# A two-layer SSD and HGRN2 trunk: the dt projection and its work moved ahead of the last gate block

**Trace summary.** The page is one execution under the profiler, slowest core; times in us unless marked ns, Lnnn a source line. Parts: engine busy times, 40 slices in busy tenths (PEclk is TensorE's granted clock), DMA queues, the critical chain, the costliest instruction groups (busy, mean ns, idle before and its releaser), DMA issues.

```text
span 2029.5 us, 29020 instructions
## 1 busy us (share of the span) xinstructions
PE 1979.6 (98%) x10636; PEld 1627.5 (80%) x10636; DVE 804.3 (40%) x1260; ACT 671.3 (33%) x907; POOL 843.4 (42%) x362
## 2 busy tenths in 40 slices
PE   7999999999989999999999999999999999999998
PEld 6888888877778888888888888888777788888887
DVE  7322211497786222221142222117978752222112
ACT  4322222343343332232232322224343332232222
POOL 3544454442223444445444444453322244444453
PEclk9999999999999999999999999999999899999999
DMA  3322333321112222233322223332211122223332
GB/s 139 122 93 93 99 95 96 99 71 62 53 58 88 84 98 98 94 95 95 103 92 96 99 94 96 96 98 84 68 60 53 54 87 98 93 97 97 97 94 92
DMA packets 55813, 181.63 MB, mean 89 GB/s; under 512 B 8368, under 2 KB 10416, under 8 KB 55728
## 3 DMA queue, kind: packets, MB, share of 16 engines
q1 hardware_dynamic: 55728, 180.52, 27.7%
HBM read 178.40 MB, written 2.10 MB: 89 GB/s over the span
## 4 chain that ended last, share of the span: by engine, by line
PE 83%; DVE 10%; issue 5%; ACT 2%; DMA 0%; DVEq 0%; SPq 0%; ACTq 0%
PE ps L1263 27%; PE ps L1264 26%; PE ps L1265 26%; DVE b L877 1%; DVE xs L909 1%; ACT th L510 1%; DVE lm L1063 1%; DVE g L856 1%; DVE w L972 0%; PE ps L1434 0%; DVE g L862 0%; PE ps L1483 0%; PE ps L1559 0%; PE ps L1278 0%; DVE b L869 0%
## 5 line engine op out<-in xcount | busy, mean ns | idle before, releaser
L437 POOL TENSOR_TENSOR wlo<-raw,whi 128x1024 fp32r<-128x1024 f32 x348 | 841.1, 2418 | 1175.2 <-ACT whi L470 610.7
L1263 PE MATMUL ps<-hhi,whi 128*128 128x512 f32 x1776 | 700.2, 394 | 11.1 <-DVE acb L895 7.7
L1265 PE MATMUL ps<-hhi,wlo 128*128 128x512 f32 x1776 | 694.5, 391 | 0.0
L1264 PE MATMUL ps<-hlo,whi 128*128 128x512 f32 x1776 | 694.3, 391 | 0.0
L1263 PEld LDWEIGHTS ps<-hhi,whi 128*128 128x128 f32 x1776 | 335.4, 189 | 87.8 <-issue 15.7
L1265 PEld LDWEIGHTS ps<-hhi,wlo 128*128 128x128 f32 x1776 | 335.1, 189 | 71.3 <-issue 0.4
L1264 PEld LDWEIGHTS ps<-hlo,whi 128*128 128x128 f32 x1776 | 335.5, 189 | 67.8
L470 ACT ACTIVATE whi<-raw 128x1024 fp32r<-128x1024 f32 x168 | 177.7, 1058 | 332.8 <-PE ps L1265 319.6
L1263 PE MATMUL ps<-ahi,whi 128*128 128x512 f32 x704 | 273.9, 389 | 0.0
L1264 PE MATMUL ps<-alo,whi 128*128 128x512 f32 x704 | 273.9, 389 | 0.0
L1265 PE MATMUL ps<-ahi,wlo 128*128 128x512 f32 x704 | 273.9, 389 | 0.0
(11 more groups left out here) (227 smaller groups left out, 1466.7 us busy)
## 6 DMA issues: line engine op xcount, KB each, us to landing
raw<-in_up SPq DMA_DIRECT2D x168, 512.0 KB, 3.2
raw<-in_mix SPq DMA_DIRECT2D x66, 512.0 KB, 3.3
raw<-in_dn SPq DMA_DIRECT2D x64, 448.0 KB, 3.3
raw<-in_dn SPq DMA_DIRECT2D x32, 512.0 KB, 3.5
raw<-in_lead SPq DMA_DIRECT2D x12, 512.0 KB, 3.3
stage<-in_x SPq DMA_DIRECT2D x4, 512.0 KB, 6.4
out<-stage SPq DMA_DIRECT2D x8, 256.0 KB, 2.7
raw<-in_mix SPq DMA_DIRECT2D x4, 256.0 KB, 2.5
```

What stands on the lines that cost most here:

```text
L437: pool.tensor_tensor(wlo[:, q, :], raw[:, q, :], whi[:, q, :].bitcast(F32), ALU.subtract).then_inc(split.sem, 1)
L1263: mm(dst, whi[:, q, s], mh, start=start, stop=False)
L1264: mm(dst, whi[:, q, s], ml, start=False, stop=False)
L1265: return mm(dst, wlo[:, q, s], mh, start=False, stop=stop)
```

**Timings so far.**

- time, median of 3 runs: 2031.18 us (2030.46 to 2033.74)
- profiled execution: time 2031.18 us, span 2029.5 us
- mean granted TensorE clock: 0.989
- TensorE (PE) busy: 1979.6 us, 98%
- VectorE (DVE) busy: 804.3 us, 40%
- ScalarE (ACT) busy: 671.3 us, 33%
- GpSimd (POOL) busy: 843.4 us, 42%
- shares of the chain that ended last: PE 83%, DVE 10%, issue 5%, ACT 2%

**Computes.**

```python
x = x + 0.5 * swiglu(rmsnorm(x, ffn1_norm), w_gate, w_up, w_down)
h = rmsnorm(x, mix_norm)
z, xbc, dt_raw, q_raw, f_raw, i_raw, g_raw = split(h @ w_in)
# SSD: 8 heads, chunks
dt = softplus(dt_raw + dt_bias)
A = -exp(a_log)
a_cum = cumsum(dt * A, axis=2)            # within a chunk
decay_end = exp(a_cum[:, :, -1:] - a_cum)
# HGRN2: 8 heads
f = lb + (1 - lb) * sigmoid(f_raw)
logf = log(f)
k = (1 - lb) * sigmoid(-f_raw)
b = cumsum(logf)                          # within a chunk of 16
qe_rel = silu(q) * exp(b - b_ref);  ke_rel = k * exp(b_ref - b)
kd = k * exp(b_last - b)
scores = mask(qe_rel @ ke_rel^T);  o = scores @ v + (q * exp(b)) @ s_prev
x = x + concat(y_ssd, y_hgrn2) @ w_out
x = x + 0.5 * swiglu(rmsnorm(x, ffn2_norm), ...)
```

**Change tried.** The dt block moves from the tenth place of the projection to the fourth, between f2 and f3; the values still follow q0. The gate of each f block is now done in one piece on VectorE, with the affine part of f that the logarithm did before, and stands one block later in the queue. VectorE does all work of pair 0's keys and tables, the dt sum and its split, and the distances and keys of pair 1 in one stretch ahead of the evacuation of q0. ScalarE takes the logarithm of dt with those of f, the exponentials of pair 1 ahead of the tanh of q0, and two of the weight copies behind it. The transposes of dt follow q1, the chunk ends follow B.

```diff
--- before.py
+++ after.py
@@ -37,8 +37,8 @@
 DN_PIECES = [(0, 8), (8, 15), (15, 22)]
 DN_BLOCKS = KD * len(DN_PIECES)
 
-PROJ = ([("f", 0), ("f", 1), ("f", 2), ("f", 3), ("q", 0)]
-        + [("q", 1), ("B", 0), ("q", 2), ("C", 0), ("dt", 0), ("q", 3), ("g", 0)]
+PROJ = ([("f", 0), ("f", 1), ("f", 2), ("dt", 0), ("f", 3)]
+        + [("q", 0), ("q", 1), ("B", 0), ("q", 2), ("C", 0), ("q", 3), ("g", 0)]
         + [(k, p) for p in range(NP) for k in ("xs", "z")]
         + [("g", 1), ("g", 2), ("g", 3)])
 NPROJ = len(PROJ)
@@ -50,7 +50,7 @@
 OUTS = [AT["B", 0], AT["C", 0], AT["g", 0], AT["z", 0]]
 
 
-VALUES_AFTER = 4
+VALUES_AFTER = 5
 VALUES = 4
 PBLOCKS = []
 for _n, (_kind, _) in enumerate(PROJ):
@@ -62,7 +62,7 @@
 def mix_row(n, k0=0):
 
     if n < 0:
-        return VALUES_AFTER + 1 + k0 // 2
+        return VALUES_AFTER + k0 // 2
     return n - (n > AT["dt", 0]) + VALUES * (n > VALUES_AFTER)
 
 
@@ -103,7 +103,7 @@
 
 TANHS = ([("q", 0), ("q", 1), ("cv", "B"), ("q", 2), ("cv", "C"), ("q", 3), ("g", 0)]
          + [x for p in range(NP) for x in (("cv", p), ("z", p))] + [("g", 1), ("g", 2), ("g", 3)])
-DVE_STEPS = 173
+DVE_STEPS = 177
 CONVS = ["B", "C", 0, 1, 2, 3]
 
 
@@ -587,12 +587,6 @@
                     ready(hg_y, p)
                     do(hg_high, ohi[:, p, :], b[:, p, :], ACT.Copy)
 
-                def gate_log(p):
-
-                    ready(f_gate, p)
-                    do(f_log, b[:, p, :], b[:, p, :], ACT.Ln, scale=par[:, OLB + p:OLB + p + 1],
-                       bias=par[:, LB + p:LB + p + 1])
-
                 def keep_up(n):
                     for i, (nn, _, _) in enumerate(PBLOCKS):
                         if nn == n:
@@ -606,27 +600,37 @@
                     if n == 2:
                         do(cleared, sm[:].rearrange("p a h t -> p (a h t)"),
                            keep16[:, 0:1].to_broadcast([P, 4 * T]), ACT.Copy)
+                    if kind == "dt":
+                        ready(dt_abs)
+                        do(dt_exp, acb[:], acb[:], ACT.Exp)
                     if n == AT["f", 3]:
                         for p in range(NP - 1):
-                            gate_log(p)
+                            ready(f_gate, p)
+                            do(f_log, b[:, p, :], b[:, p, :], ACT.Ln)
+                        ready(dt_exp)
+                        do(dt_log, acb[:], acb[:], ACT.Ln, bias=1.0)
                     if n == VALUES_AFTER:
-                        gate_log(NP - 1)
+                        ready(f_gate, NP - 1)
+                        do(f_log, b[:, NP - 1, :], b[:, NP - 1, :], ACT.Ln)
                         hi(VALUES0 + NS)
                         hg_exps(0)
                         ready(f_sum, NP - 1)
                         do(decay, dch[:].rearrange("p a j -> p (a j)"),
                            b[:].rearrange("p a t -> p (a t)")[:, CH - 1:NP * T:CH], ACT.Exp)
+                        hi(VALUES0 + 1 + NS)
+                        hg_exps(1)
                         plain_tanh("q", 0)
-                        for i in range(1, VALUES):
-                            hi(VALUES0 + i + NS)
+                        hi(VALUES0 + 2 + NS)
+                        hi(VALUES0 + 3 + NS)
                         values_copy()
                         keys_copy(0)
-                        hg_exps(1)
                     if kind == "q" and pr:
                         plain_tanh("q", pr)
                     if n == AT["B", 0]:
                         hg_out(0)
                         keys_copy(1)
+                        ready(to_end)
+                        do(to_end_exp, wend[:], wend[:], ACT.Exp)
                         conv_tanh("B")
                         hg_exps(2)
                     if n == AT["C", 0]:
@@ -636,18 +640,10 @@
                         do(b_tok, bt[:].rearrange("p c n -> p (c n)"), bank(4), ACT.Copy)
                         conv_tanh("C")
                         hg_exps(3)
-                    if kind == "dt":
-                        ready(dt_abs)
-                        do(dt_exp, acb[:], acb[:], ACT.Exp)
-                        ready(dt_exp)
-                        do(dt_log, acb[:], acb[:], ACT.Ln, bias=1.0)
                     if n == AT["g", 0]:
                         hg_out(2)
                         keys_copy(3)
                         plain_tanh("g", 0)
-                    if n == AT["xs", 0]:
-                        ready(to_end)
-                        do(to_end_exp, wend[:], wend[:], ACT.Exp)
                     if kind == "xs":
                         conv_tanh(pr)
                     if kind == "z":
@@ -861,16 +857,15 @@
                     ready(tanh, i)
                     made(tanh_used, stt(dst, th[:, i % 2, :], 1.0, half, ALU.add, ALU.mult))
 
-                def gate_first(p):
+                def gate_f(p):
 
                     ready(f_exp, p)
                     did(ts(t1[:], km[:, p, :], BIG, 1.0, ALU.min, ALU.add))
                     settle()
-                    did(dve.reciprocal(b[:, p, :], t1[:]))
-
-                def gate_last(p):
+                    did(dve.reciprocal(acc[:], t1[:]))
                     settle()
-                    made(f_gate, stt(km[:, p, :], km[:, p, :], BIG, b[:, p, :], ALU.min, ALU.mult))
+                    did(stt(km[:, p, :], km[:, p, :], BIG, acc[:], ALU.min, ALU.mult))
+                    made(f_gate, ts(b[:, p, :], acc[:], col(OLB + p), col(LB + p), ALU.mult, ALU.add))
 
                 def scan_f(p):
                     ready(f_log, p)
@@ -1121,60 +1116,57 @@
                 norm_copy(l, 1)
                 settle()
                 for n, (kind, pr) in enumerate(PROJ):
-                    if n != AT["q", 0]:
-                        evac(n)
-                    if kind == "f":
-                        if pr:
-                            gate_last(pr - 1)
-                        gate_first(pr)
+                    evac(n)
+                    if n in (1, 2):
+                        gate_f(n - 1)
+                    if kind == "dt":
+                        dt_first()
+                        gate_f(2)
                     if n == AT["f", 3]:
-                        gate_last(3)
-                    if n == AT["q", 0]:
-                        scan_f(0)
+                        gate_f(3)
+                        for p in range(NP - 1):
+                            scan_f(p)
                         hg_dist(0)
-                        for p in range(1, NP):
-                            scan_f(p)
-                        evac(n)
+                        scan_f(NP - 1)
+                        dt_rest()
                         hg_k(0)
                         hg_tables()
                         settle()
                         key_levels(0)
+                        hg_dist(1)
+                        did(dve.tensor_copy(acbs[0:8, :], acb[:]))
+                        settle()
+                        made(acb_split, tt(acbs[32:40, :], acb[:], acbs[0:8, :].bitcast(F32), ALU.subtract))
+                        hg_k(1)
+                    if n == AT["q", 0]:
                         hg_q(0)
                         query_levels(0)
-                        hg_dist(1)
-                        hg_k(1)
                         ready(cleared)
                     if n in (AT["q", 1], AT["q", 2], AT["q", 3]):
                         hg_q(pr)
                         hg_mask(pr - 1)
                         hg_states(pr - 1)
-                        if pr == 3:
-                            dt_rest()
+                        if pr == 1:
+                            dt_out()
+                        if pr == 2:
+                            end_weights()
                         key_levels(pr)
                         query_levels(pr)
-                        if pr == 3:
-                            ready(dt_sum)
-                            settle()
-                            did(dve.tensor_copy(acbs[0:8, :], acb[:]))
-                            settle()
-                            made(acb_split, tt(acbs[32:40, :], acb[:], acbs[0:8, :].bitcast(F32), ALU.subtract))
                     if kind in ("B", "C"):
+                        if kind == "B":
+                            ends()
                         convolve(kind, n)
                         hg_dist(2 if kind == "B" else 3)
                         conv_out(kind)
                         hg_k(2 if kind == "B" else 3)
-                    if kind == "dt":
-                        dt_first()
                     if n == AT["g", 0]:
                         ready(proj_out, n)
                         silu(("g", 0), g2[:, 0, :], gs[:, 0, :])
-                        dt_out()
                         cb_mask()
                     if kind == "xs":
                         if pr == 0:
                             hg_mask(3)
                             hg_states(3)
-                            ends()
                         convolve(pr, n)
                         conv_out(pr)
```

(17 more changed lines are left out.)

**Forecast.** TensorE was taken as the bound, busy 98% of the span. Per layer: minus 4.1, minus 1, plus 1.3, plus 5, or about +1.2 to +4 us; +4.5 taken for two layers gave 2035.7 us, range 2027 to 2043.

**Effect.** Run time went up by 0.62%.

The kernel after takes 2044.61 us (median of 5 runs, 2041.85 to 2049.93) against 2032.81 us before (median of 5, 2030.46 to 2035.11). The ratio is 1.0062, 95% interval 1.0044 to 1.0081: slower by 0.62%, about 12.6 us. The profiled execution of after spans 2044.7 us, 15.2 more than before. TensorE is busy for 1989.8 us of it, 10.2 more than before at the same 10636 instructions, and its mean granted clock is 0.983 instead of 0.989. So only 5.0 us of the extra span is idle time of TensorE; the other 10.2 us are matmuls that run longer.

What follows compares the result with a forecast made beforehand.

Steps and rivals of the forecast that it cites:

- only its waits can be won or lost: Where the change acts, TensorE is busy 98% of the span, so the forecast counted only changes in its waits.
- pair 1's work ahead of q0: VectorE does pair 1's distances and keys before evacuating q0: about 6.5 us after ks to the end of q0's tanh.
- The dt wait: TensorE's wait for the cumulative dt sum on the way to g0, 4.1 us a layer, should go.
- The wait of about 1 us for the first pair's state: Later state wait of TensorE, about 1 us a layer, should vanish because VectorE is then ahead.
- The lateness of ks: Before the first transpose: dt work ahead in VectorE's queue raises lateness from 1.7 us to 2 to 5, say 3.
- the size of the scores wait: Before the first scores: values copies end 11 us after ks, so TensorE waits 5 to 6 us, against 0.4.
- That the dt sum ahead of ks is the cause: Rival in a follow-up, no chance given: with the dt sum moved behind ks, under 0.3% slower than the kernel before.
- That the lowered clock costs nothing: Rival in the follow-up with unread matmuls, no chance given: lowered clock is hidden in waits; kernel takes 2044 to 2048 us.

**Why the prediction had the direction right and the size too small.**

The prediction put the kernel at 2035.7 us, 4.5 slower, with 2043 as the upper end. It took 2044.61 us, about 12.6 us slower by the ratio of 1.0062. That TensorE is the bound held; that only its waits can be won or lost did not.

**The main cause, as argued: pair 1's work ahead of q0.** The prediction said that the first scores would wait for what is made of q0, since VectorE now makes the distances and keys of the second pair of heads (pair 1) before it evacuates q0, and ScalarE does q0's tanh and the value copies behind pair 1's exponentials. That is the cause of the measured loss. This reordering alone, put into the kernel before, cost 0.52% (0.33 to 0.72%), with waits of 6.8 and 6.6 us ahead of the first scores where there had been 0.4. Undone in the kernel after, it brought the loss down from 0.62% to 0.22%, and those waits were gone.

**The dt wait.** It was to go, 4.1 us a layer. It did: 4.1 and 3.6 us before, none after. The wait of about 1 us for the first pair's state was to go as well, as VectorE would be ahead there, and it did: from 1.1 us to none. But a wait for the second pair's state is new, and the sum had no term for it. It was only 0.2 us because TensorE was late: when matmuls that nothing reads kept TensorE at its full clock, it was 2.1 us.

**The lateness of ks, the scaled keys that the first transpose needs.** Put at 3 us against 1.7 before, it was 3.5 us in both layers. The size was right partly by luck, as two things that the sum lacked had to fit: the new order also delays the weight copies, and so takes GpSimd's splits away from the stretch ahead of ks. With q0's part put back and the copies early again, ks was 8.5 us late: 2.6 us of that is the dt sum (moved away, the wait fell to 5.9 us), and 4.4 us are two splits (held back, the wait fell to 4.1 us).

**First failed step: the size of the scores wait.** The prediction took 11 us from ks to the value copies and a wait of 5 to 6 us. The value copies did end 10 us behind ks. But TensorE waited for the levels of q0 (its queries scaled by the decays), and these came after 12.8 us: two weight copies stood just ahead of the value copies, and the splits that they released held VectorE for about 4 us (2.84 and 2.78 us for steps of 0.68 and 0.76). The wait was 6.1 and 7.7 us, and 7.9 us when TensorE came to it at full clock. GpSimd was not in the sum at all. The Trainium skill states the rule behind this in "SBUF — State Buffer", section "SBUF: two separate sides": VectorE and GpSimd share one pair of ports, whoever starts first holds it for the whole instruction, and a VectorE operation with two SBUF inputs is among those that block, against a GpSimd operation that reads SBUF. By that rule, the traces agree: with three splits of GpSimd ahead of ks, two table operations with two SBUF inputs took 2.36 and 2.37 us instead of 0.17, and with two of the splits held back both were short again. A copy with one SBUF input took 2.4 us instead of 0.18 in both runs.

**Second failed step, and the one that took the time out of the range: the sum had no term for TensorE's clock.** It added up waits alone. Over both layers the waits that it spoke of grew by 7.0 us, near the top of what it had argued; the rest, about 5.6 of the 12.6 us, is left for the clock. By the profiled executions it is more: of 15.2 us, 10.2 are added busy time of TensorE at the same number of matmuls, though some of that only takes the place of waiting (1.8 us in the first layer, where TensorE reached the levels late from a slow block). The trace before had shown such a price already: 0.66 of the clock over the 5 us behind the dt wait of 4.1 us. Behind the two waits TensorE ran at 0.50 of its clock from 455 to 465 us, so that a matmul of 512 columns started every 0.427 us instead of every 0.227. When matmuls that nothing reads filled both waits, the clock stayed at 1.00, the outputs of the first pair started 5.0 us earlier in the first layer, of which 0.3 us is ks, and the loss fell from 0.62% to 0.31%, the two intervals just touching. Of the 4.7 us that are the clock's, 1.9 were waited away at the second pair's state, so that 2.8 stayed, and 2.9 in the second layer: 5.7 us, which agrees with the 5.6 above. The Trainium skill, "TensorE: Matmul & The Clock Gate", section "Wait — 56ns, not 53.3ns?", gives 426.7 ns between starts at the lower level for this size, as measured here, and 215.7 ns at the full one, where this kernel has 227.

**The rivals.** That the dt sum ahead of ks is the cause falls: moved behind ks, with all else as after, the kernel is 0.62% slower, as before that move; the 2.4 us gained at ks were lost again at the scores, where the wait grew by 4.1 and 2.6 us. That the lowered clock costs nothing, since it is hidden in waits, falls in the trace and, by the times, as far as intervals that touch allow. What stays open is how much the gates, which are now ahead of f3 by one dt block, add: the last gate ends at 424.0 us instead of 413.4, 10.7 us later (2.2 of it beside a split), while TensorE ends the values only 6.2 us later; no run undid the gates alone.

**Where the gain of the early dt went.** With q0's part put back and two copies held, the kernel came to a ratio of 0.9994 (0.9983 to 1.0004): the 4 us a layer of the dt wait were won at the g0 block, where it had stood, and half given back ahead of the first transpose, where the wait for ks stayed at 4.1 us against 1.7. These waits (dt, keys, levels, states) of both layers came to 11.2 us against 14.2, but the granted clock behind them was 0.91 (435 to 475 us) and 0.86 (1440 to 1480 us), against 1.00 and 0.96 in stretches of that length before. In the profiled executions, 2029.6 and 2029.5 us long, TensorE was idle for 4.1 us less than before and busy for 4.2 us more with the same number of matmuls: the clock took back what the waits had given.

**What to carry to other kernels.**

When work is moved ahead in one engine's queue, find the first consumer that TensorE reaches and sum the whole chain to it, with the stalls that a neighbour on a shared port adds: what ScalarE releases for GpSimd decides which VectorE operations take 2.4 us instead of 0.2. Where TensorE is the bound, a new wait of 6 us is not priced at 6 us: look at the granted clock behind the waits that are already there, add what it will take, and follow the gain to the next wait, which may swallow part of it (here 1.9 of 4.7 us). A wait removed late in a stage is not won if its work moves to an earlier point that is already late.

**What the runs showed of the hardware.**

A reciprocal of 128x512 took 3.35 us beside GpSimd's splits and away from them, while other VectorE operations were held for up to a whole split: three scans took 5.60 us where one alone took 1.21, a copy 2.38 us instead of 0.18, a difference of two SBUF operands 2.89 us instead of 0.68. Filling two waits of TensorE with 20 us of useless matmuls in all (88 of 0.227 us) made the kernel about 6 us faster; the granted clock stayed at 1.00, its level of 2.4 GHz.
